# Cross attention in a hybrid decoder layer: transposes two query blocks behind, maxima one block ahead, output tiles between the second half's blocks

## The chip, the core and the metric

The kernel runs on one core of a Trainium2 chip. Its engines are TensorE (PE: matmuls and transposes, with weight loads shown apart as PEld), VectorE (DVE), ScalarE (ACT), GpSimd (POOL) and SyncE (SP, which here only issues transfers). Each works through its own instructions in order, and they wait for one another through semaphores. TensorE writes to PSUM, eight banks of 512 float32 columns on 128 partitions; VectorE and ScalarE read it from there. The metric is the time of one execution on the device in microseconds (us).

## What is computed

One decoder layer on 1024 tokens of width 1024: a mixer, cross attention into 256 memory tokens, a mixture of experts, a final norm. The change touches the cross attention alone:

```
def memory_attention(h, m, w_mq, w_mk, w_mv, w_mo):
    q = (h @ w_mq).reshape(B, S, XA_HEADS, XA_DHEAD)      # 4 heads of 256
    k = (m @ w_mk).reshape(B, M, XA_HEADS, XA_DHEAD)      # 256 memory tokens
    v = (m @ w_mv).reshape(B, M, XA_HEADS, XA_DHEAD)
    s = jnp.einsum('bshd,bmhd->bhsm', q, k).astype(jnp.float32) * (XA_DHEAD ** -0.5)
    p = jax.nn.softmax(s, axis=-1).astype(v.dtype)
    o = jnp.einsum('bhsm,bmhd->bshd', p, v).reshape(B, S, D)
    return o @ w_mo
```

## The kernel before

Every large projection multiplies activations by a weight piece of 1024 x 256. Both are split into a high and a low part, of which three products are taken (lines 1597 to 1599). The activations' parts lie in `hS[0]` and `hS[1]`, the weights' in `wS[0]` and `wS[1]`, used in turn. ScalarE makes a piece's high part (`split_hi`, line 681), VectorE its low part (line 1047). Products go to PSUM banks 0 to 3 in turn, in an order fixed in the list `tiles`: `open_tile(n)` waits until tile n-4 is evacuated (`wait_evac`).

The cross attention follows the query projection `w_mq`, which leaves `qT`, and goes before the output projection `w_mo`. Its queries are eight blocks of 128 tokens (NT = 8), in two halves of four (HALF = 4). For block k the engines do this:

- TensorE makes the scores of four heads (line 1826, 8 matmuls of 128x256) in banks 4 and 5 for even blocks, 6 and 7 for odd ones. They wait for the exponentials of block k-2 (`p_done`).
- VectorE takes each head's maximum from there (line 1341) and scales it (line 1343).
- ScalarE makes the exponentials with that bias and their sums (line 896, four of them), into `pnat`, which holds two blocks.
- VectorE takes the reciprocals (line 1345) and normalises the block in place (line 1347).
- TensorE transposes the block's eight 128x128 parts (line 1838) into banks 0 and 1 for even blocks, 2 and 3 for odd ones.
- ScalarE copies them to `pT` in two instructions (line 907).

After four blocks come the half's eight output tiles `oT`, each 128 features x 512 tokens (line 1848, two matmuls of 128x512; a float32 matmul shows as two in the profile), in banks 0 to 3 in turn. ScalarE writes their high part (line 914), VectorE the low part (line 1355).

What sets the order is the code of each engine, a loop over k of NT + 1 steps. On TensorE step k holds the scores of block k, then the transposes of block k-1, and at k = 4 and k = 8 the eight output tiles of the half. On VectorE step k holds maximum, reciprocals and normalising of the same block k:

```
for k in range(NT + 1):
    if k < NT:
        dve.wait_ge(sc_ready, k + 1)
        ...                                    # maximum and scaling of block k
        dve.wait_ge(p_done, XH * (k + 1))
        ...                                    # reciprocals and normalising of block k
```

On ScalarE step k holds the exponentials of block k, behind a wait for the transposes of block k-2 (their buffer), then the copies of block k-1. The scores of block 0 wait for the last evacuation of `w_mq`, and the first matmul of `w_mo` for the last evacuation of `oT`.

`pT` is one buffer for both halves. It lies in the second weight buffer, so the split of `w_mo` piece 1 (ScalarE line 681, VectorE line 1047) waits for the last output tile. Behind the cross attention, the loads of `w_mo` pieces 2 and 3 wait for the split of the piece before, the splits for the tiles of the piece two before, and SyncE's first expert load for the last projection tile and the last split.

Of the kernel before, what the change touches and what calls it, by code (L numbers as in the profile page):

```python
# [14 lines left out]
ALU = mybir.AluOpType  # L15
# [7 lines left out]
P = 128  # L23
# [5 lines left out]
def hybrid_layer(nc, t, out):  # L29
# [80 lines left out]
    with ExitStack() as ctx:  # L110
# [57 lines left out]
        pT = view(RW + 16 * KB, 2 * XH, BANK)  # L168
# [232 lines left out]
        NGRP = MH * NH2  # L401

# [264 lines left out]
        def _(act):  # L667
# [222 lines left out]
            for k in range(NT + 1):  # L890
                if k < NT:
                    act.wait_ge(mx_done, k + 1)
                    if k >= 2:
                        act.wait_ge(pt_ready, k - 1)
                    for h in range(XH):
                        a(pnat[:, k % 2, h * MEM:(h + 1) * MEM],
                          psum[:, 4 + 2 * (k % 2) + h // 2, (h % 2) * MEM:(h % 2 + 1) * MEM], ACT.Exp,
                          bias=pmx[:, k, h:h + 1], scale=XSCALE, accum_out=psm[:, k, h:h + 1]).then_inc(p_done, 1)
                if k >= 1:
                    i = k - 1  # L900
                    act.wait_ge(pt_ready, i + 1)
                    if i == 0:
                        act.wait_ge(tile_out, piece_end(PIDX["w_mq", 3]))
                    if i == HALF:
                        act.wait_ge(tile_out, TIDX["oT", 0, KD - 1] + 1)
                    for q in range(2):
                        a(pT[:, 4 * q:4 * q + 4, (i % HALF) * P:(i % HALF + 1) * P],
                          psum[:, 2 * (i % 2) + q, :].rearrange("p (j s) -> p j s", j=4),
                          ACT.Copy).then_inc(pt_done, 1)
                    if i % HALF == HALF - 1:  # L910
                        hf = i // HALF
                        for c in range(KD):
                            n = TIDX["oT", 0, hf * KD + c]
                            a(hS[0][:, c, hf * BANK:(hf + 1) * BANK], out_of(n), ACT.Copy).then_inc(oT_hi, 1)
# [112 lines left out]
        def _(dve):  # L1027
# [310 lines left out]
            for k in range(NT + 1):  # L1338
                if k < NT:
                    dve.wait_ge(sc_ready, k + 1)  # L1340
                    link(v.tensor_reduce(pmx[:, k, :], psum[:, 4 + 2 * (k % 2):6 + 2 * (k % 2), :].rearrange(
                        "p b (h m) -> p (b h) m", h=2), AX.X, ALU.max))
                    v.tensor_scalar(pmx[:, k, :], pmx[:, k, :], -XSCALE, None, ALU.mult).then_inc(mx_done, 1)
                    dve.wait_ge(p_done, XH * (k + 1))
                    link(v.reciprocal(psm[:, k, :], psm[:, k, :]))
                    pk = pnat[:, k % 2, :].rearrange("p (h m) -> p h m", h=XH)
                    v.tensor_tensor(pk, pk, psm[:, k, :].unsqueeze(2).broadcast_to([P, XH, MEM]),
                                    ALU.mult).then_inc(pn_done, 1)
                if k >= 1 and (k - 1) % HALF == HALF - 1:
                    hf = (k - 1) // HALF  # L1350
                    for c in range(KD):
                        n = TIDX["oT", 0, hf * KD + c]
                        sl = (slice(None), c, slice(hf * BANK, (hf + 1) * BANK))
                        dve.wait_ge(oT_hi, hf * KD + c + 1)
                        v.tensor_tensor(hS[1][sl], out_of(n), hS[0][sl].bitcast(F32),
                                        ALU.subtract).then_inc(evac["dve"], 1)
# [213 lines left out]
        def _(pe):  # L1570
# [247 lines left out]
            wait_evac(pe, TIDX["w_mq", 3, 3])  # L1818
            JH = XD // P
            for k in range(NT + 1):  # L1820
                if k < NT:
                    if k >= 2:
                        pe.wait_ge(p_done, XH * (k - 1))
                    for h in range(XH):
                        for j in range(JH):
# [4 lines left out]
                if k >= 1:  # L1830
                    i = k - 1
                    pe.wait_ge(pn_done, i + 1)
                    if i >= 2:
                        pe.wait_ge(pt_done, 2 * (i - 1))
                    if i == HALF:
                        wait_evac(pe, TIDX["oT", 0, KD - 1])
                    for q in range(2 * XH):
                        last = te.transpose(psum[:, 2 * (i % 2) + q // 4, (q % 4) * P:(q % 4 + 1) * P],
                                            pnat[:, i % 2, q * P:(q + 1) * P], ident[:])
                    last.then_inc(pt_ready, 1)  # L1840
                    if i % HALF == HALF - 1:
                        hf = i // HALF
                        pe.wait_ge(pt_done, 2 * (i + 1))
                        for c in range(KD):
                            n = TIDX["oT", 0, hf * KD + c]
                            o = open_tile(n)
                            for m in range(MT):
                                last = te.matmul(o, vmem[:, m, c * P:(c + 1) * P], pT[:, MT * (c // JH) + m, :],  # L1848
                                                 start=(m == 0), stop=(m == MT - 1))
                            last.then_inc(tile_out, 1)  # L1850
# [157 lines left out]
```

## Time and profile before

| | |
|---|---|
| runs shown, median of 3 (lowest to highest) | 1524.75 us (1524.27 to 1526.84) |
| the profiled execution: time, span | 1524.39 us, 1522.4 us |
| mean granted clock of TensorE | 0.974 of full |
| busy: TensorE / VectorE / ScalarE | 1401.9 / 746.5 / 658.0 us |
| cross attention, first score matmul to first `w_mo` matmul | 823.94 to 905.43 us |

The times of the rows are counted from the start of the span. Rows of the timeline merge equal instructions that follow each other. A matmul's end is modelled and lies a little after the start of the next, so the cost of a group is best read from its start to the next start. In brackets stands how long the engine had been idle and what ended that. The granted clock is a share of 2.4 GHz; 0.50 is 1.2 GHz.

### The profile page before, as it was taken

How to read it: one execution, taken by the hardware profiler on the slowest of the kernel's cores; microseconds unless marked ns; L12 is line 12 of the kernel's file. 1: busy time of each engine (PE TensorE's matmuls, PEld its weight loads, DVE VectorE, ACT ScalarE, POOL GpSimd, SP SyncE). 2: the span in 40 equal slices, each digit the busy share in tenths (PEclk: the TensorE clock that was granted, in tenths of full speed). 3: DMA queues.
4: the chain of work that ended last, by engine and by line, in shares of the span. 5: the costliest groups of instructions: out<-in, count | busy, mean ns of one | idle time of the engine just before them, and what ended most of it. 6: DMA issues, size and time to landing. Idle time of an engine off the chain costs nothing.

```text
span 1522.4 us, 20193 instructions
## 1 busy us (share of the span) xinstructions
PE 1401.9 (92%) x7773; PEld 1169.4 (77%) x7774; DVE 746.5 (49%) x811; ACT 658.0 (43%) x949; POOL 205.3 (13%) x271
## 2 busy tenths in 40 slices
PE   5999999899988888999999889898999999999991
PEld 4789998688944447999887559897788888888870
DVE  6545406612055552317402431356676666886762
ACT  6223314311166663116412430242565666775653
POOL 2000022000044440000000000000131211342220
PEclk9999999999999999999999999998999999999996
DMA  4111100111000004214211010157697777998867
GB/s 147 56 56 56 32 26 1 56 56 56 1 1 0 1 20 175 70 42 144 79 56 30 0 42 28 70 194 276 224 360 243 220 230 225 332 364 296 268 228 248
DMA packets 92955, 190.64 MB, mean 125 GB/s; under 512 B 3980, under 2 KB 38920, under 8 KB 92888
## 3 DMA queue, kind: packets, MB, share of 16 engines
q1 hardware_dynamic: 85336, 163.10, 30.1%
q0 software_dynamic: 7552, 26.60, 7.1%
q8 instruction: 48, 0.79, 0.2%
q14 instruction: 19, 0.16, 0.0%
HBM read 163.99 MB, written 25.69 MB: 125 GB/s over the span
## 4 chain that ended last, share of the span: by engine, by line
PE 76%; DVE 7%; DMA 5%; issue 5%; ACT 5%; POOL 1%; SPq 0%; DVEq 0%; POOLq 0%; ACTq 0%
PE psum L1597 14%; PE psum L1598 14%; PE psum L1599 14%; PE psum L1934 5%; PE psum L1936 5%; PE psum L1935 5%; DMA expert_raw_b<-in_w_e 3%; PE psum L1950 2%; PE psum L1948 2%; PE psum L1949 2%; PE psum L1848 2%; PE psum L1779 2%; PE psum L1780 1%; PE psum L1584 1%; PE psum L1918 1%
## 5 line engine op out<-in xcount | busy, mean ns | idle before, releaser
L1597 PE MATMUL psum<-w_split,act_split 128*128 128x256 f32 x896 | 256.3, 286 | 10.8 <-DVE act_split L1306 5.0
L1598 PE MATMUL psum<-w_split,act_split 128*128 128x256 f32 x896 | 255.3, 285 | 0.0
L1599 PE MATMUL psum<-w_split,act_split 128*128 128x256 f32 x896 | 255.2, 285 | 0.0
L1597 PEld LDWEIGHTS psum<-w_split,act_split 128*128 128x128 f32 x896 | 173.9, 194 | 12.8 <-DVE act_split L1306 5.9
L1598 PEld LDWEIGHTS psum<-w_split,act_split 128*128 128x128 f32 x896 | 173.9, 194 | 0.1
L1599 PEld LDWEIGHTS psum<-w_split,act_split 128*128 128x128 f32 x896 | 173.8, 194 | 0.0
L1597 PE MATMUL psum<-act_split,w_split 128*128 128x512 f32 x384 | 151.1, 394 | 9.3 <-DVE w_split L1047 9.3
L1934 PE MATMUL psum<-act_split,xT_split 128*128 128x512 f32 x384 | 152.7, 398 | 1.9 <-DVE xT_split L1507 1.9
L1598 PE MATMUL psum<-act_split,w_split 128*128 128x512 f32 x384 | 150.8, 393 | 0.0
L1599 PE MATMUL psum<-act_split,w_split 128*128 128x512 f32 x384 | 150.6, 392 | 0.0
L1936 PE MATMUL psum<-act_split,xT_split 128*128 128x512 f32 x384 | 150.3, 391 | 0.0
L1935 PE MATMUL psum<-act_split,xT_split 128*128 128x512 f32 x384 | 150.2, 391 | 0.0
L1047 DVE TENSOR_TENSOR w_split<-arena,w_split 128x2048 fp32r<-128x2048 f32 x34 | 77.9, 2292 | 125.3 <-ACT w_split L681 118.7
L681 ACT ACTIVATE w_split<-arena 128x2048 fp32r<-128x2048 f32 x34 | 64.8, 1907 | 163.2 <-PE psum L1599 153.6
L1494 DVE TENSOR_TENSOR w_split<-expert_raw_b,w_split 128x2048 fp32r<-128x2048 f32 x46 | 104.8, 2291 | 29.0 <-ACT w_split L946 24.4
L1597 PEld LDWEIGHTS psum<-act_split,w_split 128*128 128x128 f32 x384 | 72.9, 190 | 24.8 <-DVE w_split L1047 9.7
L946 ACT ACTIVATE w_split<-expert_raw_b 128x2048 fp32r<-128x2048 f32 x46 | 85.9, 1918 | 7.4 <-DMA expert_raw_b<-in_w_e 7.4
L1934 PEld LDWEIGHTS psum<-act_split,xT_split 128*128 128x128 f32 x384 | 72.4, 189 | 16.8 <-issue 2.4
L1599 PEld LDWEIGHTS psum<-act_split,w_split 128*128 128x128 f32 x384 | 72.9, 190 | 15.4
L1598 PEld LDWEIGHTS psum<-act_split,w_split 128*128 128x128 f32 x384 | 72.9, 190 | 15.2
L1936 PEld LDWEIGHTS psum<-act_split,xT_split 128*128 128x128 f32 x384 | 72.5, 189 | 15.7
L1935 PEld LDWEIGHTS psum<-act_split,xT_split 128*128 128x128 f32 x384 | 72.6, 189 | 14.5
(326 smaller groups left out, 2531.1 us busy)
## 6 DMA issues: line engine op xcount, KB each, us to landing
expert_raw_b<-in_w_e SPq DMA_DIRECT2D x64, 1024.0 KB, 8.4
expert_raw_a<-in_w_e SPq DMA_DIRECT2D x32, 1024.0 KB, 6.8
arena<-in_w_in SPq DMA_DIRECT2D x14, 1024.0 KB, 5.3
arena<-in_x SPq DMA_DIRECT2D x16, 512.0 KB, 6.7
arena<-in_w_out SPq DMA_DIRECT2D x4, 1024.0 KB, 5.2
arena<-in_w_mk SPq DMA_DIRECT2D x4, 1024.0 KB, 5.1
arena<-in_w_mv SPq DMA_DIRECT2D x4, 1024.0 KB, 5.1
arena<-in_w_mq SPq DMA_DIRECT2D x4, 1024.0 KB, 5.1
```

The costliest lines, as they stand in the source:

```text
L681: a(wS[p % 2][0], raws[raw_no[p]], ACT.Copy).then_inc(w_hi, 1)
L946: a(eparts[q][0], eraw[q], ACT.Copy).then_inc(w2_hi, 1)
L1047: v.tensor_tensor(wS[p % 2][1], raws[raw_no[p]], wS[p % 2][0].bitcast(F32), ALU.subtract).then_inc(w_lo, 1)
L1494: v.tensor_tensor(eparts[q][1], eraw[q], eparts[q][0].bitcast(F32), ALU.subtract).then_inc(w2_lo, 1)
L1597: te.matmul(o, lhs(0, k), rhs(0, k), start=(k == 0), stop=False)
L1598: te.matmul(o, lhs(0, k), rhs(1, k), start=False, stop=False)
L1599: last = te.matmul(o, lhs(1, k), rhs(0, k), start=False, stop=(k == n - 1))
L1779: te.matmul(psum[:, 2 + i % 2, lo:BANK], ones[:], Rb[i % NRB][:, lo:BANK], start=True, stop=False)
L1848: last = te.matmul(o, vmem[:, m, c * P:(c + 1) * P], pT[:, MT * (c // JH) + m, :], start=(m == 0), stop=(m == MT - 1))
L1934: te.matmul(o, xTs[0][:, k, :], w[0][:, k, :], start=(k == 0), stop=False)
L1935: te.matmul(o, xTs[0][:, k, :], w[1][:, k, :], start=False, stop=False)
L1936: last = te.matmul(o, xTs[1][:, k, :], w[0][:, k, :], start=False, stop=(k == KD - 1))
```

## The change

The names k, NT, HALF and KD = 8 are as before. Four things change:

1. On TensorE step k holds the scores of block k and then the transposes of block k-2 (it was k-1). They always go to banks 2 and 3, and wait for ScalarE's copies of block k-3.
2. On VectorE step k holds the maximum of block k and then reciprocals and normalising of block k-1.
3. The output tiles of the first half come two at a time, in banks 0 and 1, in steps 6 to 9. Those of the second half follow in step 10, in banks 0, 1, 4 and 5. The loops have NT + 3 steps. `pT` becomes two buffers; the second lies in the half of `hS[1]` that the second half's low parts later fill, so VectorE waits there for the second tile of each pair.
4. At the start, each head's scores of block 0 wait for that head's part of `qT` only. At the end, the first two tiles of `w_mo`, which read tokens of the first half, no longer wait for the last evacuation of `oT`.

```
+        def o_tiles(k):
+            at = 2 * (k - HALF - 2)
+            return range(at, at + 2) if 0 <= at < KD else range(KD, 2 * KD) if k == NT + 2 else ()
+        def o_bank(c):
+            return c % 2 if c < KD else (0, 1, 4, 5)[c % 4]
...
ScalarE
-            for k in range(NT + 1):
+            for k in range(NT + 3):
                 if k < NT:
                     act.wait_ge(mx_done, k + 1)
                     if k >= 2:
...
-                if k >= 1:
-                    i = k - 1
+                i = k - 2
+                if 0 <= i < NT:
                     act.wait_ge(pt_ready, i + 1)
...
+                for c in o_tiles(k):
+                    act.wait_ge(tile_out, TIDX["oT", 0, c] + 1)
+                    a(hS[0][:, c % KD, c // KD * BANK:(c // KD + 1) * BANK], psum[:, o_bank(c), :],
+                      ACT.Copy).then_inc(oT_hi, 1)
...
VectorE
                     v.tensor_scalar(pmx[:, k, :], pmx[:, k, :], -XSCALE, None, ALU.mult).then_inc(mx_done, 1)
-                    dve.wait_ge(p_done, XH * (k + 1))
+                i = k - 1
+                if 0 <= i < NT:
+                    dve.wait_ge(p_done, XH * (i + 1))
...
+                for c in o_tiles(k):
+                    sl = (slice(None), c % KD, slice(c // KD * BANK, (c // KD + 1) * BANK))
+                    if c >= KD and c % 2 == 0:
+                        dve.wait_ge(tile_out, TIDX["oT", 0, c + 1] + 1)
+                    dve.wait_ge(oT_hi, c + 1)
...
TensorE
-            wait_evac(pe, TIDX["w_mq", 3, 3])
...
                     for h in range(XH):
+                        if k == 0:
+                            wait_evac(pe, TIDX["w_mq", h, 3])
...
-                if k >= 1:
-                    i = k - 1
+                i = k - 2
+                if 0 <= i < NT:
                     pe.wait_ge(pn_done, i + 1)
-                    if i >= 2:
-                        pe.wait_ge(pt_done, 2 * (i - 1))
-                    if i == HALF:
-                        wait_evac(pe, TIDX["oT", 0, KD - 1])
+                    if i:
+                        pe.wait_ge(pt_done, 2 * i)
...
+                for c in o_tiles(k):
+                    if c == 0:
+                        pe.wait_ge(pt_done, 2 * HALF)
+                    if c == KD:
+                        pe.wait_ge(pt_done, 2 * NT)
+                        pe.wait_ge(p_done, XH * NT)
+                    if c >= 2:
+                        wait_evac(pe, TIDX["oT", 0, c - 2 if c < KD + 2 else max(c - 4, KD - 1)])
...
-            wait_evac(pe, TIDX["oT", 0, 2 * KD - 1])
-            for c in range(2):
-                N_piece("w_mo", c, hS)
+            pe.wait_ge(w_lo, PIDX["w_mo", 0] + 1)
+            for i in range(NT // 2):
+                if i == NT // 4:
+                    wait_evac(pe, TIDX["oT", 0, 2 * KD - 1])
+                N_tile("w_mo", 0, i, hS)
+            N_piece("w_mo", 1, hS)
```

In what follows `arena` and `work` are the large on-chip memories that hold `qT`, keys, `pT` and `pnat`. TensorE, start of the stage, before (line 1826 is scores, line 1838 transposes): blocks 0 and 1, the transposes of block 0, and so on.

```order
L1826 MATMUL psum<-arena 128x256 [waits evac_act]
L1826 MATMUL psum<-arena 128x256 x15
L1838 MATMUL psum<-ident,work 128x128 [waits pn_done]
L1838 MATMUL psum<-ident,work 128x128 x7
L1826 MATMUL psum<-arena 128x256 [waits p_done]
L1826 MATMUL psum<-arena 128x256 x7
L1838 MATMUL psum<-ident,work 128x128 [waits pn_done]
```

The same place after the change (line 1834 is scores, line 1844 transposes):

```order
L1834 MATMUL psum<-arena 128x256 [waits evac_act]
L1834 MATMUL psum<-arena 128x256 x9
L1834 MATMUL psum<-arena 128x256 [waits p_done]
L1834 MATMUL psum<-arena 128x256 x7
L1844 MATMUL psum<-ident,work 128x128 [waits pn_done]
L1844 MATMUL psum<-ident,work 128x128 x7
L1834 MATMUL psum<-arena 128x256 [waits p_done]
L1834 MATMUL psum<-arena 128x256 x7
L1844 MATMUL psum<-ident,work 128x128 [waits pt_done,pn_done]
```

Three blocks of scores now stand ahead of the first transposes, the first row being head 3's of block 0, and the transposes of block 1 have a wait for ScalarE's copies (`pt_done`).

VectorE at the start of the stage, before (maximum, scaling, reciprocals, normalising):

```order
L1341 TENSOR_REDUCE pmx<-psum 128x4 [waits sc_ready]
L1343 TENSOR_SCALAR pmx<-pmx 128x4 [waits dve_chain]
L1345 RECIPROCAL psm<-psm 128x4 [waits p_done]
L1347 TENSOR_TENSOR work<-work,psm 128x1024 [waits dve_chain]
L1341 TENSOR_REDUCE pmx<-psum 128x4 [waits sc_ready]
```

And after:

```order
L1347 TENSOR_REDUCE pmx<-psum 128x4 [waits sc_ready]
L1349 TENSOR_SCALAR pmx<-pmx 128x4 [waits dve_chain]
L1347 TENSOR_REDUCE pmx<-psum 128x4 [waits sc_ready]
L1349 TENSOR_SCALAR pmx<-pmx 128x4 [waits dve_chain]
L1353 RECIPROCAL psm<-psm 128x4 [waits p_done]
L1355 TENSOR_TENSOR work<-work,psm 128x1024 [waits dve_chain]
L1347 TENSOR_REDUCE pmx<-psum 128x4 [waits sc_ready]
```

The maximum of the next block has moved ahead of the wait for the exponentials of this one.

TensorE in the second half, after the change (line 1856 is output tiles): steps 6 to 8. Before, this stretch was scores and transposes alone, with the eight tiles of line 1848 in one run ahead of it.

```order
L1844 MATMUL psum<-ident,work 128x128 [waits pt_done,pn_done]
L1844 MATMUL psum<-ident,work 128x128 x7
L1856 MATMUL psum<-arena,work 128x512 [waits pt_done]
L1856 MATMUL psum<-arena,work 128x512 x3
L1834 MATMUL psum<-arena 128x256 [waits p_done]
L1834 MATMUL psum<-arena 128x256 x7
L1844 MATMUL psum<-ident,work 128x128 [waits pt_done,pn_done]
L1844 MATMUL psum<-ident,work 128x128 x7
L1856 MATMUL psum<-arena,work 128x512 [waits evac_dve]
L1856 MATMUL psum<-arena,work 128x512
L1856 MATMUL psum<-arena,work 128x512 [waits evac_dve]
L1856 MATMUL psum<-arena,work 128x512
```

From the third tile on, a tile waits for VectorE's evacuation of the tile two before.

## Rows read from the trace of the kernel before

**Rows 1.** The page, busy time of the engines, first engine alone

```profile
PE 1401.9 (92%) x7773; PEld 1169.4 (77%) x7774; DVE 746.5 (49%) x811; ACT 658.0 (43%) x949; POOL 205.3 (13%) x271
```

**Rows 2.** Windows: length, busy us by engine, granted clock, DMA share, GB/s

```profile
core 0: us, PE busy (x) PEld busy (x) DVE busy (x) ACT busy (x) POOL busy (x), PEclk, DMA share, GB/s
823.09:905.43 82.34, 69.14 (x258) 44.27 (x257) 32.92 (x48) 34.31 (x98) 3.15 (x4) 0.94 0.01 1
832.00:840.00 8.00, 7.16 (x40) 6.21 (x41) 4.58 (x7) 4.20 (x16) 0.00 (x0) 1.00 0.01 2
852.00:855.00 3.00, 3.00 (x5) 1.04 (x4) 0.03 (x1) 0.60 (x1) 0.00 (x0) 0.50 0.00 0
887.00:893.00 6.00, 5.84 (x7) 2.52 (x8) 0.69 (x1) 0.70 (x2) 0.00 (x0) 0.50 0.00 0
```

**Rows 3.** Waits, 812 to 930 us: total us, times, longest

```profile
PE psum L1838 <- DVE work L1347: 6.7, 7, 3.7
PE psum L1848 <- ACT arena L907: 4.4, 2, 3.2
```

**Rows 4.** Timeline of TensorE: start, us, line, operation, shapes, [idle before, releaser]

```profile
822.86 0.39 PE L1599 MATMUL psum<-act_split,w_split 128*128 128x512 f32 x1
823.94 7.17 PE L1826 MATMUL psum<-arena 128*128 128x256 f32 x32 [0.69 <-ACT arena L886]
832.62 1.09 PE L1838 MATMUL psum<-ident,work 128*128 128x128 f32 x8 [1.50 <-DVE work L1347]
833.54 3.62 PE L1826 MATMUL psum<-arena 128*128 128x256 f32 x16
...
851.23 15.70 PE L1848 MATMUL psum<-arena,work 128*128 128x512 f32 x32 [3.19 <-ACT arena L907]
866.76 3.62 PE L1826 MATMUL psum<-arena 128*128 128x256 f32 x16
870.22 1.04 PE L1838 MATMUL psum<-ident,work 128*128 128x128 f32 x8
...
884.89 1.09 PE L1838 MATMUL psum<-ident,work 128*128 128x128 f32 x8 [3.68 <-DVE work L1347]
887.16 16.86 PE L1848 MATMUL psum<-arena,work 128*128 128x512 f32 x32 [1.17 <-ACT arena L907]
905.43 0.39 PE L1597 MATMUL psum<-w_split,act_split 128*128 128x256 f32 x1 [1.41 <-DVE act_split L1355]
```

**Rows 5.** Timeline of VectorE, the same columns

```profile
827.69 1.22 DVE L1341 TENSOR_REDUCE pmx<-psum 128x4 f32<-128x1024 f32 x1 [21.44 <-PE psum L1826]
...
832.48 1.22 DVE L1341 TENSOR_REDUCE pmx<-psum 128x4 f32<-128x1024 f32 x1
...
835.90 0.18 DVE L1345 RECIPROCAL psm<-psm 128x4 f32<-128x4 f32 x1 [2.00 <-ACT work L896]
...
859.01 0.69 DVE L1355 TENSOR_TENSOR act_split<-psum,act_split 128x512 fp32r<-128x512 f32 x1 [1.02 <-ACT act_split L914]
...
870.42 1.23 DVE L1341 TENSOR_REDUCE pmx<-psum 128x4 f32<-128x1024 f32 x1 [2.13 <-PE psum L1826]
```

**Rows 6.** Timeline of ScalarE, the same columns

```profile
823.29 0.60 ACT L886 ACTIVATE arena<-psum 128x512 f32<-128x512 f32 x1 [4.84 <-PE psum L1599]
...
833.94 0.47 ACT L896 ACTIVATE work<-psum,pmx 128x256 f32<-128x256 f32 x1 [2.85 <-DVE pmx L1343]
...
835.75 1.10 ACT L907 ACTIVATE arena<-psum 128x512 f32<-128x512 f32 x2
...
850.08 1.10 ACT L907 ACTIVATE arena<-psum 128x512 f32<-128x512 f32 x2
...
858.38 0.60 ACT L914 ACTIVATE act_split<-psum 128x512 fp32r<-128x512 f32 x1 [1.12 <-PE psum L1848]
...
866.96 0.60 ACT L914 ACTIVATE act_split<-psum 128x512 fp32r<-128x512 f32 x1 [1.12 <-PE psum L1848]
```

**Rows 7.** Chain of work that ended last, in order of time: start, us, what

```profile
951.86 1.92 ACT w_split L681
953.80 2.30 DVE w_split L1047
```

More of the change, by code:

```diff
@@ L903, in _ @@
                         act.wait_ge(tile_out, piece_end(PIDX["w_mq", 3]))
[L904 to L905 removed]
                     for q in range(2):
[L907 to L908 removed]
+                        a(pT[i // HALF][:, 4 * q:4 * q + 4, (i % HALF) * P:(i % HALF + 1) * P],
+                          psum[:, 2 + q, :].rearrange("p (j s) -> p j s", j=4),
                           ACT.Copy).then_inc(pt_done, 1)
[L910 to L914, printed above, removed]
+                for c in o_tiles(k):
+                    act.wait_ge(tile_out, TIDX["oT", 0, c] + 1)
+                    a(hS[0][:, c % KD, c // KD * BANK:(c // KD + 1) * BANK], psum[:, o_bank(c), :],
+                      ACT.Copy).then_inc(oT_hi, 1)
             for c in range(4):
@@ L1337, in _ @@
                 begin_piece(PIDX["w_mq", c])
-            for k in range(NT + 1):
+            for k in range(NT + 3):
                 if k < NT:
@@ L1343, in _ @@
                     v.tensor_scalar(pmx[:, k, :], pmx[:, k, :], -XSCALE, None, ALU.mult).then_inc(mx_done, 1)
-                    dve.wait_ge(p_done, XH * (k + 1))
-                    link(v.reciprocal(psm[:, k, :], psm[:, k, :]))
-                    pk = pnat[:, k % 2, :].rearrange("p (h m) -> p h m", h=XH)
-                    v.tensor_tensor(pk, pk, psm[:, k, :].unsqueeze(2).broadcast_to([P, XH, MEM]),
-                                    ALU.mult).then_inc(pn_done, 1)
[L1349 to L1356, printed above, removed]
+                i = k - 1
+                if 0 <= i < NT:
+                    dve.wait_ge(p_done, XH * (i + 1))
+                    link(v.reciprocal(psm[:, i, :], psm[:, i, :]))
+                    pk = pnat[:, i % 2, :].rearrange("p (h m) -> p h m", h=XH)
+                    v.tensor_tensor(pk, pk, psm[:, i, :].unsqueeze(2).broadcast_to([P, XH, MEM]),
+                                    ALU.mult).then_inc(pn_done, 1)
+                for c in o_tiles(k):
[3 more added lines that the diff above has]
+                    dve.wait_ge(oT_hi, c + 1)
+                    v.tensor_tensor(hS[1][sl], psum[:, o_bank(c), :], hS[0][sl].bitcast(F32),
+                                    ALU.subtract).then_inc(evac["dve"], 1)
             for c in range(2):
@@ L1815, in _ @@
                 T_piece("w_mq", c, hS, normed=NT + MT)
-            wait_evac(pe, TIDX["w_mq", 3, 3])
             JH = XD // P
-            for k in range(NT + 1):
+            for k in range(NT + 3):
                 if k < NT:
@@ L1839, in _ @@
                                             pnat[:, i % 2, q * P:(q + 1) * P], ident[:])
                     last.then_inc(pt_ready, 1)
[L1841 to L1850, printed above, removed]
@@ L1851, in _ @@
-            wait_evac(pe, TIDX["oT", 0, 2 * KD - 1])
-            for c in range(2):
-                N_piece("w_mo", c, hS)
+                for c in o_tiles(k):
[6 more added lines that the diff above has]
+                        wait_evac(pe, TIDX["oT", 0, c - 2 if c < KD + 2 else max(c - 4, KD - 1)])
+                    for m in range(MT):
+                        last = te.matmul(psum[:, o_bank(c), :], vmem[:, m, c % KD * P:(c % KD + 1) * P],
+                                         pT[c // KD][:, MT * (c % KD // JH) + m, :], start=(m == 0), stop=(m == MT - 1))
+                    last.then_inc(tile_out, 1)
```

6 lines of the change are left out of this document (3 added, 3 removed).

## The prediction

> **What bounds the kernel now.** I read the page's engine line first: TensorE is busy 92% of the span [rows 1], so a microsecond matters where it waits or runs slowly, or where its own work grows. Next comes the stage by windows [rows 2]: from the end of the query projection at 823.09 to the first output-projection matmul at 905.43 lie 82.34 us, in which VectorE is busy 32.92 us and ScalarE 34.31 us. Neither is near its limit; whatever is lost on TensorE is lost to handoffs. Then the waits [rows 3] and the three engines' timelines [rows 4 to 6] give the sizes. I call S(k) the scores of block k, T(k) its transposes, O a 128x512 output tile.
>
> TensorE's own work at full clock: S takes 3.46 us (866.76 to 870.22), T 0.92 (832.62 to 833.54), both by start to next start [rows 4]; O takes 1.716, since ScalarE is released for the tiles at 858.38 and at 866.96, five tiles later [rows 6]. The stage is 8 x 3.46 + 8 x 0.92 + 16 x 1.716 = 62.50 us. So 19.8 of the 82.34 us are something else:
> - 0.85 between the projection and S(0), which waits for the last evacuation (822.86 + 0.23 to 823.94) [rows 4, 6];
> - 6.7 before transposes, for VectorE's scaled probabilities [rows 3]: 1.50 before T(0), 3.68 before T(7) [rows 4];
> - 4.4 before the two groups of output tiles, for ScalarE's last copy [rows 3], and 1.41 at the end, for the last split [rows 4];
> - about 4.8 of half clock: the granted clock reads 0.50, 1.2 GHz, in 852 to 855 and in 887 to 893 [rows 2]. The first eight tiles took 15.53 us from start to next start and not 13.73; the second eight 16.86 where the first show 15.70 by the same measure. That is 1.80 + (1.80 + 1.16) = 4.76. In both places TensorE had first stood idle over 3 us, 3.19 before 851.23 and 3.68 before 884.89 [rows 4];
> - the rest, 1.7, is gaps of 0.2 or so before transposes and the tails of modelled matmul ends.
>
> **What sets a block's time before.** VectorE takes the maximum and its scaling (1.46 us until ScalarE's exponentials can start: 832.48 to 833.94), then sits through them (1.96: 833.94 to 835.90), then normalises, then takes the next maximum, which was ready long before [rows 5, 6]. One round is 832.48 - 827.69 = 4.79 us, more than TensorE's 3.46 + 0.92 = 4.38.
>
> **The change, step by step.** No arithmetic and no transfer is added. With the maximum one block ahead, VectorE no longer waits inside a block, and its work of 4.79 - 1.96 = 2.83 us a block is below 4.38. Three things remain, and I follow them with durations of the rows. The latencies from the end of S(k): 0.20 to the maximum (870.22 to 870.42), 1.46 to the exponentials, so 1.66; 1.96 to their visible end, so 3.62; or 1.81 to the first copy of a transposed block (833.94 to 835.75), 1.10 for the two copies and 0.05 until TensorE starts (850.08 + 1.10 to 851.23) [rows 4 to 6]. The copies of block k-2 stand behind the exponentials of block k, so they are done 1.66 + 1.81 + 1.15 = 4.62 us after the end of S(k).
>
> (a) S(0) starts at 823.09, as the order in front of this shows: only head 3 needs the last evacuation, 2.6 us later, and that ends at 823.89 [rows 6]. S(1) ends at 830.01. S(2) needs the exponentials of block 0: 826.55 + 3.62 = 830.17, a stall of 0.16. T(0) starts at 833.63, its input being there at about 833.1 (maximum of block 1 from 830.2, 1.4, then 1.5 for normalising).
>
> (b) The added wait: transposes now use one pair of PSUM banks, so T(i) waits for the copies of block i-1, which are 4.62 after the end of S(i+1), while TensorE would come at 4.38. Behind it on TensorE stand the next S and, later, the output tiles. A stall of 0.24 delays the next S and so is not paid again right away: the ring is 0.92 + 3.46 + 4.62 = 9.00 us for two blocks, 4.50 a block. T(1) 838.25, T(2) 842.63, T(3) 847.25, T(4) 851.63: two stalls of 0.24. This is also the bound that the change keeps: 4.50 in place of 4.79.
>
> (c) Output tiles between blocks: two tiles are 3.43 us, so a step is 7.8 us on TensorE and covers the ring of the others. O(0), O(1) 852.55 to 855.98; S(7) to 859.44; T(5), O(2), O(3) to 863.79; T(6) waits for the copies of block 5, which stand behind the exponentials of block 7: 859.44 + 4.62 = 864.06, a stall of 0.27. O(4) then waits for the evacuation of O(2), which ScalarE can begin only behind those copies, at 863.9: plus 0.63 to VectorE and 0.69 there (858.38 to 859.01) [rows 5, 6], so 865.28, a stall of 0.30. O(4), O(5), T(7), O(6), O(7) end at 873.06. VectorE's and ScalarE's extra work in a step, 2 x 0.69 and 2 x 0.6, lies beside these 7.8 us. O(8) to O(15) follow with no wait: the copies of block 7 are done by about 871.
>
> (d) The end: the output projection's first two tiles read the first half only, so they start when O(15) is issued, at 873.06 + 8 x 1.716 = 886.79. The last split, formerly on the path for 1.41, is needed 11.5 us later. All stalls come to 1.21: 62.50 + 1.21 = 63.71, and 823.09 + 63.71 = 886.80. No TensorE gap is above 0.3 us, and with gaps of 1.5 and less the row of 832 to 840 reads clock 1.00 [rows 2, 4], so I take full clock; the 4.8 us come back too.
>
> The sum: 905.43 - 886.80 = 18.6 us. **What is late next:** nothing up to here is fixed in time. The next stall is the last pair of weight pieces, split for 1.92 + 2.30 us from 951.86 [rows 7]; it hangs on a tile of the output projection, and the expert loads wait for its last tile, so both move with it. From the profiled execution's 1524.39: 1505.8; its median of runs is 0.36 higher, so 1506.1. I say 1506.0.
>
> **Rules weighed against the rows.** In the waits of before, transposes wait for VectorE alone, never for ScalarE's copies [rows 3]; they alternate between two pairs of banks, and the change leaves one. The Trainium skill, "Perfetto Trace Analysis", section Optimizing Tensor Performance, asks that independent matmul groups rotate through different PSUM banks so that evacuation overlaps the next group; that speaks against this part. Taken strictly it puts a stall at every block, which is rival 2's time; by the ring worked out in (b) only every second block pays.
>
> **Rivals.**
> 1. The clock still falls. Interleaved groups with small gaps may not hold it as eight tiles in a row do. Price: the two dips of before, 4.8 us, come again: 1510.8. Against it: the denser stretch after has no gap over 0.3, and clock 1.00 was read with larger ones. The Trainium skill, "TensorE: Matmul & The Clock Gate", section A second HAM failure mode, tells of a kernel whose frequent small gaps at PSUM hand-overs made the clock swing between its levels; the row of 832 to 840, with such gaps at 1.00, does not agree with it here.
> 2. The handoffs cost more than read. If every T(i) pays at each block (ring of 4.79, as before, for four rounds: 4 x 0.41 instead of 0.48) and each of the six evacuation waits before O(8) costs 0.2, this is +1.2 + 1.2: 1508.5. The evacuation ring has little slack: 0.20 + 0.63 + 0.69 + 0.05 = 1.57 against the 1.716 of one tile.
> 3. Slower than before. The ring of 9.00 us holds one block and not two, if S(k+1) can't run while block k is in ScalarE. Then 8 x 9.00 + 27.5 = 99.5 us, 17.2 more than 82.34: 1541.9. It decides from a block time of (82.34 + 3.05 - 27.46) / 8 = 7.24 us. Against it: before, S(2) was already running at 833.54 while ScalarE began on block 1 at 833.94 [rows 4, 6]; two pairs of score banks exist.
> 4. The gain is absorbed: a later point does not move with the stage, and the time stays 1524.4. For it, only that transfers share the later stretch. Against it: every load there is released by a tile.
>
> **How the numbers follow.** My forecast 0.76, its own range 1504.8 (no stall at all) to 1507.5; rival 1 0.10; rival 2 0.08; rival 3 0.02; rival 4 0.03, of which I count none as faster; 0.01 for part of the gain below 0.2%. The range runs from a little below the stall-free sum, 1504.0, to just above rival 1, 1511.0; it leaves out rivals 3 and 4. About 0.2%, 3 us, is what a measurement of this kernel can tell from no change. Faster 0.94, same 0.04, slower 0.02.
>
> **What would show it.** Right: the first output-projection matmul near 886.8 at an otherwise unchanged start of the stage; maxima about 4.5 us apart in the first half; waits of TensorE for ScalarE's copies of 0.2 to 0.3 in place of those for VectorE's normalising; clock 1.00 through the stage; and the distance from that matmul to the end of the span unchanged (617 us). Step (b) is wrong if maxima are 4.8 or more apart; (c) if S(7) starts late or TensorE waits over 1 us for evacuations; (d) if the projection waits at its start; the clock term if it reads below 1 between 824 and 887. The forecast as a whole fails if the part behind 905 grows or shrinks by more than 1 us.

## The result and the profile after

| | before | after |
|---|---|---|
| median of the runs of the comparison | 1524.51 us (4 runs, 1523.98 to 1526.84) | 1504.61 us (4 runs, 1502.45 to 1507.53) |
| ratio, 95% interval | | 0.9863 [0.9846, 0.9881] |
| profiled execution: time, span | 1524.39, 1522.4 us | 1502.68, 1500.7 us |

By the ratio the change saves 20.9 us [18.1, 23.5], where 18.6 were forecast; the two medians lie 19.9 us apart. 0.9863 of the 1524.75 us shown at first is 1503.9 us, 0.1 us below the range of 1504.0 to 1511.0. So the direction and the account of the stage held, and the size was 2.3 us short. This comparison alone can't tell 18.6 from 20.9; a second one of the same two kernels, below, gives 22.1 us [19.8, 24.2]. Where the surplus lies is what most of the experiments ask.

The timeline of TensorE after the change, answering to [rows 4] (line 1834 is scores, 1844 transposes, 1856 output tiles, 1604 to 1606 the output projection):

```profile
823.60 10.82 PE L1834 MATMUL psum<-arena 128*128 128x256 f32 x48
834.25 1.04 PE L1844 MATMUL psum<-ident,work 128*128 128x128 f32 x8
835.13 3.62 PE L1834 MATMUL psum<-arena 128*128 128x256 f32 x16
838.97 1.06 PE L1844 MATMUL psum<-ident,work 128*128 128x128 f32 x8 [0.23 <-ACT arena L914]
839.87 3.62 PE L1834 MATMUL psum<-arena 128*128 128x256 f32 x16
843.33 1.04 PE L1844 MATMUL psum<-ident,work 128*128 128x128 f32 x8
...
848.05 1.06 PE L1844 MATMUL psum<-ident,work 128*128 128x128 f32 x8 [0.23 <-ACT arena L914]
...
860.17 1.04 PE L1844 MATMUL psum<-ident,work 128*128 128x128 f32 x8
861.04 3.60 PE L1856 MATMUL psum<-arena,work 128*128 128x512 f32 x8
864.88 1.06 PE L1844 MATMUL psum<-ident,work 128*128 128x128 f32 x8 [0.25 <-ACT arena L914]
866.01 3.70 PE L1856 MATMUL psum<-arena,work 128*128 128x512 f32 x8
869.55 1.04 PE L1844 MATMUL psum<-ident,work 128*128 128x128 f32 x8
870.42 17.36 PE L1856 MATMUL psum<-arena,work 128*128 128x512 f32 x40
887.21 0.68 PE L1604 MATMUL psum<-w_split,act_split 128*128 128x256 f32 x1
```

The stage, from the first score matmul to the first of the output projection, is 887.21 - 823.60 = 63.61 us; the forecast had 63.71. The waits for ScalarE's copies stand at transposes 1, 3 and 6 and nowhere else, 0.23 to 0.25 us each, as the ring of two blocks gave them. From transposes 1 to transposes 3 it is 9.08 us, forecast 9.00. TensorE's list of waits over 812 to 900 us, which answers to [rows 3], has one line left, and the window over the stage, which answers to [rows 2], reads full clock:

```profile
PE psum L1844 <- ACT arena L914: 0.7, 3, 0.2
```

```profile
824.00:887.00 63.00, 62.21 (x254) 41.96 (x254) 30.90 (x46) 32.40 (x96) 2.48 (x3) 1.00 0.01 2
```

VectorE waited for the exponentials in every block before, as its list of waits over 812 to 930 us shows; after the change that line is gone:

```profile
DVE psm L1345 <- ACT work L896: 16.0, 8, 2.0
```

VectorE's timeline, which answers to [rows 5], shows the maximum of block 1 ahead of the reciprocals of block 0, and VectorE idle before each maximum now, waiting for the scores and no longer for the exponentials:

```profile
830.70 1.23 DVE L1347 TENSOR_REDUCE pmx<-psum 128x4 f32<-128x1024 f32 x1 [2.02 <-PE psum L1834]
831.96 0.17 DVE L1349 TENSOR_SCALAR pmx<-pmx 128x4 f32<-128x4 f32 x1
832.04 0.17 DVE L1353 RECIPROCAL psm<-psm 128x4 f32<-128x4 f32 x1
832.24 1.23 DVE L1355 TENSOR_TENSOR work<-work,psm 128x1024 f32<-128x1024 f32 x1
834.46 1.23 DVE L1347 TENSOR_REDUCE pmx<-psum 128x4 f32<-128x1024 f32 x1 [0.99 <-PE psum L1834]
```

But the part behind the stage did not just move. The chain of work that ended last, answering to [rows 7], has the last split at 933.94, 46.73 us behind the start of the output projection; before it was 46.43. The first expert matmul of each kernel's TensorE timeline is:

```profile
1054.73 0.48 PE L1934 MATMUL psum<-act_split,xT_split 128*128 128x512 f32 x1
```

```profile
1034.72 0.50 PE L1946 MATMUL psum<-act_split,xT_split 128*128 128x512 f32 x1 [0.32 <-DVE xT_split L1514]
```

That is 149.30 us behind the output projection's first matmul before (the first of the two rows), and 147.51 after. So the distance from that matmul to the end of the span fell from 617.0 to 613.5 us, by more than the 1 us at which the prediction said that it fails.

The boundary between the stage and what follows is good to 0.3 us: where no wait holds back the first matmul of the output projection, it starts 0.52 us ahead of the second in the record (887.21), and behind a wait 0.22 us (905.43). That is why the last split, too, lies 0.3 us further behind it after the change.

### The profile page after: what moved, and what is told of

It reads as the page before. It is cut to its first block, busy times and chain, and to the rows that moved or that the text cites. A ratio compares the mean times of both kernels' runs of the same rounds, so it can differ in the third digit from the quotient of the medians.

```text
span 1500.7 us, 20181 instructions
## 1 busy us (share of the span) xinstructions
PE 1395.2 (93%) x7773; PEld 1166.6 (78%) x7774; DVE 745.7 (50%) x811; ACT 657.8 (44%) x949; POOL 208.9 (14%) x271
## 4 chain that ended last, share of the span: by engine, by line
PE 78%; DVE 6%; DMA 5%; issue 5%; ACT 4%; POOL 1%; SPq 0%; DVEq 0%; POOLq 0%; ACTq 0%
PE psum L1604 15%; PE psum L1605 14%; PE psum L1606 14%; PE psum L1946 5%; PE psum L1948 5%; PE psum L1947 5%; DMA expert_raw_b<-in_w_e 3%; PE psum L1962 2%; PE psum L1960 2%; PE psum L1961 2%; PE psum L1856 2%; PE psum L1786 2%; PE psum L1834 1%; PE psum L1787 1%; PE psum L1591 1%
```

## The landmarks of all profiles

All from the TensorE timelines and the first and last starts of a line, in us. "Stage" is from the first score matmul to the first of the output projection; "behind" from there to the first expert matmul; "experts" from there to the start of the last matmul of the kernel; "ratio" is the time against the kernel before, run beside it.

| kernel | stage | behind | experts | span | median (runs) | ratio, 95% |
|---|---|---|---|---|---|---|
| before | 81.49 | 149.3 | 433.8 | 1522.4 | 1524.51 (4) | |
| before, once more | 82.12 | 149.1 | 435.6 | 1525.8 | 1525.91 (12) | 1.0003 [0.9992, 1.0015] |
| after | 63.61 | 147.5 | 432.9 | 1500.7 | 1504.61 (4) | 0.9863 [0.9846, 0.9881] |
| after, once more | 63.62 | 147.6 | 435.6 | 1506.0 | 1504.07 (4) | 0.9855 [0.9841, 0.9870] |
| copies first | 62.18 | 149.3 | 432.0 | 1501.7 | 1503.61 (4) | 0.9854 [0.9839, 0.9869] |
| maxima not ahead | 66.86 | 148.4 | 432.9 | 1507.2 | 1510.74 (5) | 0.9910 [0.9895, 0.9924] |
| tiles in one run | 74.88 | 149.9 | 432.7 | 1517.2 | 1518.53 (6) | 0.9952 [0.9936, 0.9969] |
| ends undone | 65.73 | 148.2 | 432.4 | 1504.0 | 1508.20 (4) | 0.9892 [0.9868, 0.9915] |
| 8 more transposes | 64.79 | 149.8 | 432.5 | 1504.3 | 1507.01 (4) | 0.9889 [0.9863, 0.9915] |
| copies first, 13 more transposes | 63.92 | 147.3 | 437.7 | 1507.1 | 1504.47 (4) | 0.9854 [0.9836, 0.9871] |
| copies first, idle filled by transposes | 62.19 | 146.3 | 432.9 | 1499.0 | 1501.50 (5) | 0.9847 [0.9833, 0.9861] |
| the same by matmuls | 62.19 | 146.2 | 435.0 | 1503.2 | 1501.97 (5) | 0.9842 [0.9828, 0.9856] |
| the same, longer fillers in the router too | 62.18 | 146.2 | 432.4 | 1500.0 | 1502.54 (5) | 0.9849 [0.9836, 0.9863] |
| before, idle filled by transposes | 81.98 | 146.2 | 436.6 | 1523.2 | 1523.71 (11) | 0.9986 [0.9976, 0.9997] |

## Experiments: is the surplus noise?

**The changed kernel and the kernel before once more**, no edit.

> The changed kernel once more. In its first profile the stage (first score matmul to first output-projection matmul) took 63.61 us, as forecast (63.71), but the rest of the span behind it took 613.5 us against 617.0 before, and its four runs lie 5 us apart. Theory N (what lies behind the stage varies from execution to execution, whatever the change): stage 63.6 again, rest anywhere from 613 to 618, runs spread over several us. Theory A (the change itself shortens the rest): stage 63.6, rest 613.5 within 0.5.

> The kernel before once more. Stage 81.5 us from 823.94 by both theories. Theory N: the rest of the span differs from the 617.0 of the first profile by up to some us. Theory A: 617.0 within 0.5, and never near 613.5.

Both theories were half right. The stage of the changed kernel repeats to 0.01 us; that of before does not (81.49 and 82.12). Ahead of the stage, the last matmul of the query projection starts at 823.37 and 825.32 us in the two profiles of the changed kernel, 2.0 us apart. The rest of the span, from the start of the output projection on, was 613.5 and 616.8 us after, 617.0 and 619.3 before. The columns tell two parts apart. The expert stage scatters (432.9 and 435.6; 433.8 and 435.6), by one wait of TensorE for the low part of one expert's weights, some 350 us into that stage. The transfer came late: in the changed kernel ScalarE, which makes the high part, stood idle 4.58 and 2.72 us for the two halves in the repeat, 3.40 and 0.61 in the first profile. The list of TensorE's waits in the expert stage has, in the two repeats, before first:

```profile
PE psum L1948 <- DVE w_split L1494: 2.9, 1, 2.9
```

```profile
PE psum L1960 <- DVE w_split L1501: 3.1, 1, 3.1
```

In the first profiles that wait was 1.1 us before and absent after. The 2.7 us of the expert stage and the 2.0 us ahead of the cross attention make up 4.7 of the 5.3 us between the spans of the changed kernel's two profiles. But the column "behind" repeats in the two profiles of each: 149.3 and 149.1 before, 147.5 and 147.6 after.

## Experiments: the parts of the stage

**ScalarE's copies ahead of its exponentials.** In each step of ScalarE's loop:

```
             for k in range(NT + 3):
+                i = k - 2
+                if 0 <= i < NT:
+                    ...        # wait for pt_ready, two copies of block i to pT
                 if k < NT:
                     ...        # four exponentials of block k
-                i = k - 2
-                if 0 <= i < NT:
-                    ...
```

> The changed kernel with ScalarE's two copies of block k-2 ahead of its exponentials of block k in each step. Theory of the ring (transposes wait 0.24 us every second block because the copies stand behind the exponentials): the copies are done about 2.3 us after the end of S(k), 2 us before TensorE comes, so the stalls ahead of transposes 1, 3 and 6 (0.23, 0.23, 0.25 in the first profile) go; exponentials start 0.5 us later, hidden. Stage 62.6 to 62.9 in place of 63.6. Rival (the exponentials are what is late, the copies only stand beside them): later exponentials delay scores or output tiles, stage 63.6 to 65.

Stage 62.18, and TensorE's list of waits over 812 to 900 us is empty. So the stalls were the copies' place in ScalarE's queue. The exponentials start 2.05 us behind their scores instead of 1.67 and delayed no matmul. One pair of banks for the transposes costs nothing once its emptying comes early enough. The Trainium skill, "Perfetto Trace Analysis", section Optimizing Tensor Performance, asks for independent groups to rotate through PSUM banks. The trace does not agree with a need for it in this place. The median is not below that of the changed kernel by more than the intervals, since "behind" rose by 1.8 us as the stage fell by 1.4.

**Maxima not ahead.** VectorE normalises the block whose maximum it has just taken:

```
-                i = k - 1
+                i = k
                 if 0 <= i < NT:
                     dve.wait_ge(p_done, XH * (i + 1))
```

> The changed kernel with VectorE's order of before: maximum, then reciprocals and normalising of the same block. Theory (VectorE's round through the exponentials sets 4.79 us a block): maxima 4.8 us apart in the first half, TensorE waits 0.4 to 2.3 us per block there, S(7) ends some 3.6 us later, stage about 67.2, time about 3.6 us more than the changed kernel. Rival (transposes two blocks behind already cut the loop, the maxima ahead bring nothing): stage 63.6, no difference.

Stage 66.86, 3.25 more; the time is 6.1 to 6.7 us more than the two medians of the changed kernel, of which the landmarks give 3.25 + 0.85; the other 2.0 to 2.6 us are not explained. TensorE waits for copies again before five sets of transposes:

```profile
842.27 1.06 PE L1844 MATMUL psum<-ident,work 128*128 128x128 f32 x8 [2.12 <-ACT arena L914]
...
847.05 1.06 PE L1844 MATMUL psum<-ident,work 128*128 128x128 f32 x8 [0.25 <-ACT arena L914]
...
851.82 1.06 PE L1844 MATMUL psum<-ident,work 128*128 128x128 f32 x8 [0.26 <-ACT arena L914]
```

The starts lie 4.78 us apart, and so do VectorE's maxima (833.00, 837.77, 842.54): the round of before. So the maxima ahead carry their share although the transposes are two blocks behind.

**The first half's tiles in one run**, in step 6, all else as in the changed kernel:

```
-            at = 2 * (k - HALF - 2)
-            return range(at, at + 2) if 0 <= at < KD else range(KD, 2 * KD) if k == NT + 2 else ()
+            return range(KD) if k == HALF + 2 else range(KD, 2 * KD) if k == NT + 2 else ()
```

> The changed kernel with the first half's eight output tiles in one run in step 6, ahead of S(7), instead of two per step. Theory: then nothing covers the handoffs of the last blocks. Transposes 6 wait 3.7 us for copies that stand behind the last exponentials, transposes 7 and the second half's first tile 1.35 us each, where the changed kernel loses 0.6 in the same place: stage 63.6 + 5.8 = 69.4 us, and up to 2 us more if the 3.7 us of idle bring the half clock, as 3.68 us did before. Rival (spreading the tiles matters little, the handoffs run in parallel anyway): stage under 65.

Stage 74.88, 11.3 more where 5.8 to 7.8 were expected. The handoffs are those foreseen, but the cost was more:

```profile
855.06 3.60 PE L1855 MATMUL psum<-arena,work 128*128 128x512 f32 x8
860.02 10.57 PE L1855 MATMUL psum<-arena,work 128*128 128x512 f32 x24 [1.36 <-DVE act_split L1361]
870.43 3.62 PE L1833 MATMUL psum<-arena 128*128 128x256 f32 x16
873.88 1.04 PE L1843 MATMUL psum<-ident,work 128*128 128x128 f32 x8
878.60 1.94 PE L1843 MATMUL psum<-ident,work 128*128 128x128 f32 x8 [3.68 <-ACT arena L913]
881.80 1.94 PE L1843 MATMUL psum<-ident,work 128*128 128x128 f32 x8 [1.27 <-ACT arena L913]
884.91 15.92 PE L1855 MATMUL psum<-arena,work 128*128 128x512 f32 x32 [1.18 <-ACT arena L913]
```

The idle 3.68 us bring the half clock: the two next sets of transposes take 1.94 and not 1.06 us, and the last eight tiles 15.4 (884.91 to 900.27) instead of some 13.4. A wait that I had not listed is the 1.36 before the third tile: with two banks only, it needs the first tile's evacuation, and ScalarE was in the exponentials of block 6 and the copies behind them until 858.6. Spreading the tiles is thus the dearest of the three parts to undo, because it covers four handoffs and keeps the clock. The 11.3 us are its price in the changed kernel, with two banks for these tiles, and not its share of the gain over the kernel before, which used four.

**The ends undone**, the first wait and the last as before:

```
+            wait_evac(pe, TIDX["w_mq", 3, 3])
...
-                        if k == 0:
-                            wait_evac(pe, TIDX["w_mq", h, 3])
...
             pe.wait_ge(w_lo, PIDX["w_mo", 0] + 1)
+            wait_evac(pe, TIDX["oT", 0, 2 * KD - 1])
             for i in range(NT // 2):
-                if i == NT // 4:
-                    wait_evac(pe, TIDX["oT", 0, 2 * KD - 1])
```

> The changed kernel with the waits of before at both ends: scores of block 0 behind the last evacuation of the query projection, the first output-projection matmul behind the last evacuation of the output tiles. Theory: 0.85 us at the start, 1.4 to 1.6 us at the end; from the last query-projection matmul to the first output-projection matmul 66.0 us instead of 63.8. Rival: the ends overlap with other waits, under 1 us in all.

From the last matmul of the query projection (its start) to the first of the output projection it is 66.80 us, against 63.84 in the changed kernel: 2.96, of which 0.84 at the start and 2.12 at the end. The end cost 0.5 more than expected; the idle time there reads 1.46, and 0.3 of the rest is that the first matmul behind no wait starts early in the record and lasts 0.68 us.

## Experiments: why the part behind moved

Two spells of half clock lie there. Both kernels stand idle 4.4 us for the last split of the output projection's weights, and again in the router. Windows of 48 to 58 us behind the first matmul of the output projection, before, after, and with the copies first:

```profile
953.43:963.43 10.00, 7.28 (x42) 7.28 (x43) 3.12 (x15) 1.10 (x2) 1.75 (x7) 0.66 0.14 52
```

```profile
935.21:945.21 10.00, 6.98 (x47) 6.98 (x48) 3.12 (x15) 1.40 (x2) 1.75 (x7) 0.83 0.14 52
```

```profile
934.57:944.57 10.00, 6.98 (x40) 6.98 (x41) 3.12 (x15) 1.40 (x2) 1.75 (x7) 0.66 0.14 52
```

The granted clock is 0.66 before and with the copies first, 0.83 after; "behind" goes the same way (149.3, 149.3, 147.5). All ten profiles without a filler fall into these two groups. Where the stage took 63.61, 63.62, 63.92, 65.73 or 66.86 us the window reads 0.83, and "behind" is 147.3 to 148.4; where it took 62.18, 64.79, 74.88, 81.49 or 82.12 us, 0.66, and 149.1 to 149.9. In the second group the half clock begins while TensorE still stands idle (from 46.5 to 50.5 us the clock reads 0.78 to 0.93), in the first only when it works again (1.00).

Some 1.2 of the 1.8 us come later, in the router. There the granted clock is the same in both kernels over 128 to 150 us, 0.77, but the half clock falls on other instructions. The transposes of the gathered tokens, last before the expert stage, run at it before and not after:

```profile
1033.43:1055.43 22.00, 15.72 (x95) 15.02 (x94) 13.40 (x23) 5.13 (x4) 3.24 (x2) 0.77 0.74 268
1050.18 1.94 PE L1918 MATMUL psum<-ident,arena 128*128 128x128 f32 x8 [2.59 <-DMA arena<-normed_rows,slot_of]
```

```profile
1015.21:1037.21 22.00, 16.71 (x98) 15.25 (x97) 14.58 (x20) 5.97 (x4) 3.24 (x2) 0.77 0.70 253
1031.15 1.06 PE L1930 MATMUL psum<-ident,arena 128*128 128x128 f32 x8 [1.51 <-DMA arena<-normed_rows,slot_of]
```

To see whether the arrival time decides this, I added work of no use at the end of the stage.

**8 more transposes**, and **13 more with the copies first**:

```
+            for _ in range(8):
+                te.transpose(psum[:, 6, 0:P], ident[:], ident[:])
             pe.wait_ge(w_lo, PIDX["w_mo", 0] + 1)
```

> The changed kernel with 8 more transposes (0.88 us of work without use) ahead of the output projection; nothing behind them is altered. From the first output-projection matmul to the first expert matmul it took 147.5 and 147.6 us in two profiles of the changed kernel, but 149.3 and 149.2 in two of before and 149.3 with the copies first: two spells of half clock behind idle waits last differently long. Theory P (how long such a spell lasts hangs on when TensorE arrives at it, so a small shift of the stage changes it): this distance moves to another value between 147.5 and 149.3. Rival R (it is a property of the changed stage, or fixed by the distance from the projection): 147.5 again, and the span grows by the 0.88.

> The kernel with ScalarE's copies first (stage 62.18) and 13 more transposes, 1.42 us, ahead of the output projection, which bring its stage to the 63.6 us of the changed kernel. Theory P: the distance from the first output-projection matmul to the first expert matmul goes from 149.3 back to 147.5, so the added work costs nothing at the end. Rival R: it stays at 149.3 and the span grows by 1.4 us.

The stages became 64.79 and 63.92 (1.18 and 1.74 more). "Behind" went from 147.5 to 149.8 in the one and from 149.3 to 147.3 in the other. So added work of 1.18 us cost 3.5 us up to the first expert matmul, and added work of 1.74 us cost -0.3. The same window with 13 more transposes reads as in the changed kernel:

```profile
936.32:946.32 10.00, 7.30 (x48) 7.30 (x49) 3.12 (x15) 1.08 (x2) 1.75 (x7) 0.83 0.15 54
```

Theory P came true in both: how long the spell lasts goes with when TensorE arrives, in a way that a shift of some 1.5 us turns round. Each of these two kernels was profiled once, and their times (1507.01 and 1504.47 us) do not differ from those of the kernels without the added work by more than the intervals. So that the turns repeat is not shown; the three profiles of two kernels whose stages took 63.6 to 63.9 us agree within 0.3 us.

**The idle time filled**, by 36 transposes or by 17 float32 matmuls, with the copies first:

```
+            for _ in range(36):
+                te.transpose(psum[:, 6, 0:P], ident[:], ident[:])
             pe.wait_ge(w_lo, NP)
```

> The kernel with ScalarE's copies first, and 36 transposes of the identity (3.9 us, result unused) in the 4.38 us in which TensorE stands idle for the last split of the output projection's weights. In all profiles so far a spell of half clock follows that idle time; it reads 0.50 from about 50 to 54 or 56 us after the first output-projection matmul. Theory P (the spells behind the stage are what made the distance to the first expert matmul vary, 147.3 to 149.8): filling the idle time removes this spell if transposes hold the clock; it costs 0.9 to 1.7 us, so the distance falls from 149.3 to 147.6 or lower. Rival R (the spell hides beside other waits): distance 149 to 150.

> The same with 17 float32 matmuls of 128x128 on the identity (3.7 us) in place of the 36 transposes. If transposes hold the clock like matmuls, both kernels give the same clock rows and the same distance, 147.6 or lower; if only matmuls hold it, this one alone reads 1.00 from 48 to 58 us behind the first output-projection matmul.

"Behind" is 146.3 and 146.2, 3.0 less than with the copies first alone, and the window reads full clock with the transposes:

```profile
934.91:944.91 10.00, 9.54 (x82) 9.30 (x81) 3.82 (x16) 1.40 (x2) 1.75 (x7) 1.00 0.15 54
```

The saving was more than the 1.7 of the forecast. The first spell alone was worth 2.2: the router's 48 transposes without use start 114.79 us behind the output projection's first matmul and not 116.98. The other 0.8 came in the router, where the second spell ended earlier and left the transposes of the gathered tokens at full clock (1.07 us, 1.92 without the filler). Transposes and matmuls did the same.

**Longer fillers in the router as well.** There every kernel already has such transposes without use, `keep_busy(n)`; here 56 become 70, and the 20 ahead of the gathered tokens become 40:

> As with the 36 transposes, and longer fillers in the router: 70 instead of 56 transposes before the block table, 40 instead of 20 before the gathered tokens, where TensorE now idles 2.16 and 2.59 us and the second spell of half clock lies (132 to 148 us behind the first output-projection matmul). If the fillers hold the clock, the second spell shrinks and the distance to the first expert matmul falls by up to 1.5 us more; rival: at half clock the fillers take twice their time, 7 us where 6.2 are free, and delay the expert stage by 1 us or more.

"Behind" stayed at 146.2. One of the two waits was gone from the list of waits, the other fell from 2.1 to 0.6 us, and there was less half clock (0.84 over 128 to 150 us, 0.77 with the one filler). But the 40 transposes took 7.32 us, most of it at half clock, and took up what was won. So both expectations came half true: no gain, no loss.

**The filler in the kernel before:**

> The kernel before with the same 36 transposes in the idle time ahead of the last weight pieces. Theory P: the distance from the first output-projection matmul to the first expert matmul, 149.2 to 149.3 in two profiles, falls to 146.3 as in the three kernels with that filler, with the same clock rows; the time falls by about 2.9 us to 1522.7. Then, with the spell out of both, the changed cross attention (copies first) against the old one is worth the stage alone, 82.6 - 62.4 = 20 us. Rival R (the filler works only in the changed kernel, whose stage has another clock history): distance stays above 148.

"Behind" fell from 149.3 and 149.1 to 146.2, as in the changed kernels, and the time by the ratio 0.9986 [0.9976, 0.9997], 2.1 us with an interval of 0.5 to 3.7, which holds the 3.0 of the landmarks. With the spell out of both kernels, what is left between this one and the one with copies first and filler is the stage: 81.98 - 62.19 = 19.8 us in profiles. The medians of these two separate comparisons differ by 1523.71 - 1501.50 = 22.2 us and their ratios by 21.2, of which the scatter of the expert stage is part (436.6 and 432.9 in the two profiles).

The kernel with copies first and the transposes in the idle time has the shortest span of all, 1499.0. Its landmarks are 1.4 + 1.2 us better than those of the changed kernel; its ratio, 0.9847 [0.9833, 0.9861], overlaps with that of the changed kernel, so the times alone don't show it better.

## Why the prediction was right in the stage and short in the sum

- **What bounds the kernel, and the round of 4.79 us:** right. With the maxima back in their place, they lie 4.77 to 4.79 apart; in the changed kernel 4.5 on average in the first half (834.46 to 847.86 in three blocks).
- **(a) the start:** right. S(0) follows 0.23 us behind the start of the last projection matmul instead of 1.08. T(0) came 10.65 us after S(0), forecast 10.54.
- **(b) the ring of the copies:** right in place and size, 0.23 at T(1) and T(3), forecast 0.24; taking the copies out of the exponentials' shadow removed all of it.
- **(c) tiles between blocks:** right. Counted from S(0), T(6) was forecast at 40.97 and came at 41.28, O(4) at 42.19 and 42.41. The price I gave to grouping them in the experiment was too low by 3.5 to 5.5 us.
- **(d) the end and the clock:** right, stage 63.61 for 63.71; rival 1 fell, with clock 1.00 throughout, over gaps of 0.23 to 0.25 us. The Trainium skill, "TensorE: Matmul & The Clock Gate", section A second HAM failure mode, tells of a kernel in which frequent small gaps made the clock swing. The window over the whole stage does not agree with it here. The row of 832 to 840, on which the prediction rested this, holds only the last 0.6 us of the gap of 1.50 ahead of T(0); the window over the changed stage is the firmer ground.
- **The step that failed is "what is late next: both move with it".** I took the part behind the stage as rigid, a change of nothing in the sum. The wait for the last split did move with it, 4.39 us in both kernels. But the half clock behind it lasted less long, and that in the router fell on other instructions: 149.30 us became 147.51, 1.8 us less. The wait that brings the first spell, 4.4 us for the split of [rows 7], stood in my own text as the next stall, and I had priced the same effect inside the stage at 4.8 us without carrying it further. With the spell filled in both kernels the distance is the same, 146.2 and 146.3 us, so the difference is this spell and what follows from it.
- **A smaller miss in the same sum:** I took before's stage from one execution, 81.49. Three profiles of that unchanged stage (before, before once more, before with the filler) read 81.49, 82.12 and 81.98, mean 81.9, so the stage gives 0.4 more. It is the half clock again: over the last 23 us of the stage the granted clock reads 0.85 in the first and 0.78 in the other two. The prediction's 4.8 us for it came from the first. From the last projection matmul on, the stage saved 82.57 - 63.84 = 18.7 us; 18.7 + 0.4 + 1.8 is the 20.9 of the ratio, but that they meet so exactly is chance. The spans of the first two profiles differ by 21.7: 18.7 in the stage, 1.8 behind it, 0.9 in the expert stage and 0.8 after that, less 0.5 ahead of the stage. The last three are of the size of the scatter, 2 us ahead of the stage and 3 in the expert stage, and that they average out between the kernels is assumed, not shown.
- **The range:** its low end was the stage without stalls and 0.8 us more. It held nothing for the part behind, and so ended 0.1 us above the result. By the difference of the medians, 19.9 us, the result would lie just inside.
- **Rivals 2 to 4:** the ratio excludes no change and slower, and its upper end, 1506.6 us, excludes 1508.5; the handoffs cost what the rows said. Not tried: transposes two blocks behind alone, with everything else as before.

## What to carry to other kernels

Where three engines pass blocks round, write down the ring from rows, with the number of blocks in it: 9.00 us for two blocks gave the three waits for copies here within 0.02 us. The place of a short copy in a queue can matter more than its length, and independent work spread between the handoffs covers them and keeps the clock; bringing the tiles together again cost 11.3 us. When a stage is shortened, look behind it for idle waits that bring half clock: what they cost went with when the engine arrived, from 147.3 to 149.9 us for the same work here, and a filler of transposes or matmuls in a 4.4 us wait brought it to 146.2 or 146.3 in four kernels.

## What was not expected of the hardware

- A spell of half clock behind the same 4.4 us of idle time read 0.83 or 0.66 over ten us. "Behind" repeated to 0.2 us in the two profiles of the kernel before and of the changed one, and was turned round, in one profile each, by 1.2 to 1.7 us of added work ahead of it.
- 36 transposes held the granted clock at 1.00 through a wait of 4.4 us just as 17 float32 matmuls did.
- Added work can shorten the way to a later point: with 1.74 us more in the stage, the first expert matmul came 0.3 us earlier relative to the stage's start.
